# A fused MoE kernel: routing by VectorE's max and max-index, ranks from bf16 matmuls, and the scatter of one expert pair woven into the gather of the next

### What does this kernel compute?

```python
def hierarchical_moe(x, ...):            # 512 tokens, 4 groups of 8 experts, top-2 in the best group
    g_prob = softmax(xf @ w_group + b_group)
    g_sel = argmax(g_prob); g_w = g_prob[g_sel]
    e_logits = (xf @ w_expert + b_expert)[group g_sel]           # 8 of 32
    top_p, top_i = top_k(softmax(e_logits), 2)
    gate = g_w * top_p / sum(top_p)
    ...
    # per assignment of a token to an expert, e being the expert:
    y[token] += ((silu(xs @ w_gate[e]) * (xs @ w_up[e])) @ w_down[e]) * gate
```

### Which lines change?

In the routing the group logits are padded from 4 to 8 columns with very negative biases. VectorE's max (the eight largest of a row) and max-index find the group, logits outside it get a large negative penalty, and the same two operations find the two experts. Two one-hot matrices in bf16 go into the rank matmuls, 56 in place of 28, with bf16 constants. The 0/1 slot matrix of the first pair is made right after the ranks; ranks are now counted from one. The gates are computed after that, and the shifted ranks and the pass count after the first gathered rows are stored. In the pairs, the transposition of the slot matrix comes right after up and waits for the silu only; a scatter tile of the pair before stands ahead of each group of twelve gather matmuls, the hidden rows are turned after the second group, and VectorE adds four tiles, stores half of the gathered rows, and does so again. ScalarE stores the hidden rows ahead of the turned matrix. The last pair of a stage keeps its scatter in one piece.

```diff
-    cols["iota"] = np.broadcast_to(np.arange(CAP), (P, CAP))
-    cols["prio"] = np.broadcast_to(EPG - np.arange(EPG), (P, EPG))
+    cols["iota1"] = np.broadcast_to(1 + np.arange(CAP), (P, CAP))
+    cols["index"] = np.broadcast_to(np.arange(NE), (P, NE))
...
-        cols[f"b_route{l}"] = on_every_row(np.concatenate([i["moe_b_group"][l], i["moe_b_expert"][l]]))
+        no = np.zeros((D, NGP - NG), np.float32)
+        cols[f"w_route{l}"] = weight_tiles(np.concatenate([i["moe_w_group"][l], no, i["moe_w_expert"][l]], 1))
+        no = np.full(NGP - NG, -LARGE, np.float32)
...
+        self.onehot = k.arena[:, 9216:9344].bitcast(BF16).rearrange("p (i c e) -> p i c e", i=NT, c=2)
...
-    def gather(self, pe, sg, g):
+    def gather(self, pe, sg, g, scattered=None, hidden=None):
 
         k = self.k
         pe.wait_ge(sg.chosen, g + 1)
+        if scattered is not None:
+            self.scatter_ready(pe, sg, scattered)
         for half in range(2):
             bank = k.banks[half]
             for a in range(4):
                 c = 4 * half + a
+                if scattered is not None:
+                    self.scatter_one(pe, sg, scattered, c)
                 for i in range(NT):
                     for j, part in enumerate(self.parts):
                         mm = pe.matmul(bank[:, a * P:(a + 1) * P], part[:, i, c * P:(c + 1) * P], self.S[:, i, :],
                                        start=i == j == 0, stop=i == NT - 1 and j == 2)
-            mm.then_inc(sg.x_full, 1)
+                if a == 3:
+                    mm.then_inc(sg.x_full, 1)
+                if c == 1 and hidden is not None:
+                    self.turn_hidden(pe, sg, hidden)
...
-        pe.wait_ge(sg.hid, g + 1)
+        pe.wait_ge(sg.silu, g + 1)
...
+    def scatter_one(self, pe, sg, g, j):
+
+        k = self.k
+        i, n = j // 2, j % 2
+        pe.wait_ge(sg.sc_added, 8 * g + j + 1)
+        pe.matmul(k.banks[6 + n], self.turned[:, i, :], self.y[:, 0, n, :], start=True, stop=False)
+        pe.matmul(k.banks[6 + n], self.turned[:, i, :], self.y[:, 1, n, :], start=False,
+                  stop=True).then_inc(sg.sc_full, 1)
+
+    def scatter(self, pe, sg, g):
+        self.scatter_ready(pe, sg, g)
         for j in range(8):
-            i, n = j // 2, j % 2
-            pe.wait_ge(sg.sc_added, 8 * g + j + 1)
-            pe.matmul(k.banks[6 + n], self.turned[:, i, :], self.y[:, 0, n, :], start=True, stop=False)
-            pe.matmul(k.banks[6 + n], self.turned[:, i, :], self.y[:, 1, n, :], start=False,
-                      stop=True).then_inc(sg.sc_full, 1)
...
+    def add_scattered(self, dve, sg, g, tiles=range(8)):
+        k = self.k
+        for j in tiles:
             i, n = j // 2, j % 2
...
         bank, free = k.R.fill()
         pe.wait_ge(k.R.free, free)
         pe.wait_ge(self.routed, self.routed0 + 1)
         for i in range(NT + 1):
             for j in range(min(i + 1, NT)):
-                mm = pe.matmul(bank[:, i * NE:(i + 1) * NE], k.c("supper") if j == i else k.c("ones"),
-                               self.member[:, j, :], start=j == 0, stop=j == min(i, NT - 1))
+                for choice in range(2):
+                    mm = pe.matmul(bank[:, i * NE:(i + 1) * NE], k.supper16 if j == i else k.ones16,
+                                   self.onehot[:, j, choice, :], start=j == choice == 0,
+                                   stop=j == min(i, NT - 1) and choice == 1)
         mm.then_inc(k.R.full, 1)
 
...
             self.gate_up(pe, sg, g, wait, w, alone, free_first=not first)
-            if not first:
+            self.turn(pe, sg, g)
+            if last:
+                self.turn_hidden(pe, sg, g)
                 self.scatter(pe, sg, g - 1)
-            self.turn(pe, sg, g)
-            self.turn_hidden(pe, sg, g)
-            if not last:
-                self.gather(pe, sg, g + 1)
+            else:
+                self.gather(pe, sg, g + 1, None if first else g - 1, g)
             self.down(pe, sg, g, wait, w, alone)
...
+            self.store_hidden(act, sg, g, alone)
             self.store_turned(act, sg, g, alone)
-            self.store_hidden(act, sg, g, alone)
             self.store_down(act, sg, g)
...
+        narrow_sum(k, dve, logits, NGP + NE, 64)
         link(dve.tensor_tensor(logits, logits, bias, ALU.add))
-        groups, experts = logits[:, :, 0:NG], logits[:, :, NG:NG + NE]
-
-        link(dve.tensor_reduce(t["gmax"], groups, AX.X, ALU.max))
-        dve.tensor_tensor(t["gdiff"], groups, spread(t["gmax"], NG), ALU.subtract).then_inc(self.rexp, 1)
-        self.first_of(link, dve, groups, t["gmax"], t["geq"], t["gtop"], t["group"], NG)
-
-        link(dve.tensor_tensor(t["spreadl"], experts.rearrange("p a (g e) -> p a g e", g=NG),
-                               spread(t["group"], EPG), ALU.mult))
-        link(dve.tensor_reduce(t["el"], t["spreadl"].rearrange("p a g e -> p a e g"), AX.X, ALU.add))
-
-        link(dve.tensor_reduce(t["m1"], t["el"], AX.X, ALU.max))
-        self.first_of(link, dve, t["el"], t["m1"], t["eq"], t["top"], t["one1"], EPG)
-        link(dve.scalar_tensor_tensor(t["el2"], t["one1"], -3.0e38, t["el"], ALU.mult, ALU.add))
-        link(dve.tensor_reduce(t["m2"], t["el2"], AX.X, ALU.max))
-        self.first_of(link, dve, t["el2"], t["m2"], t["eq"], t["top"], t["one2"], EPG)
-        dve.tensor_tensor(t["ediff"], t["m2"], t["m1"], ALU.subtract).then_inc(self.rexp, 1)
+        groups, experts = logits[:, :, 0:NGP], logits[:, :, NGP:NGP + NE]
+
+        def step(i, ins):
+            ins.then_inc(k.dlink.sem, 1)
+            k.dlink.n += 1
+            if i == NT - 1:
+                dve.wait_ge(k.dlink.sem, k.dlink.n)
+
+        for i in range(NT):
+            step(i, dve.max(t["gmax"][:, i, :], groups[:, i, :]))
+        for i in range(NT):
+            step(i, dve.max_index(gat[:, i, :], t["gmax"][:, i, :], groups[:, i, :]))
+        dve.tensor_tensor(t["gdiff"], groups[:, :, 0:NG], t["gmax"][:, :, 0:1].broadcast_to([P, NT, NG]),
+                          ALU.subtract).then_inc(self.rexp, 1)
+        link(dve.tensor_tensor(t["penalty"], index[:, 0:NG].unsqueeze(1).broadcast_to([P, NT, NG]),
+                               gat[:, :, 0:1].broadcast_to([P, NT, NG]), ALU.not_equal))
+        link(dve.tensor_scalar(t["penalty"], t["penalty"], -LARGE, None, ALU.mult))
+        link(dve.tensor_tensor(t["masked"].rearrange("p a (g e) -> p a g e", g=NG),
+                               experts.rearrange("p a (g e) -> p a g e", g=NG), spread(t["penalty"], EPG), ALU.add))
+        for i in range(NT):
+            step(i, dve.max(t["emax"][:, i, :], t["masked"][:, i, :]))
+        for i in range(NT):
+            step(i, dve.max_index(eat[:, i, :], t["emax"][:, i, :], t["masked"][:, i, :]))
+        dve.tensor_tensor(self.onehot, index.unsqueeze(1).unsqueeze(1).broadcast_to([P, NT, 2, NE]),
+                          spread(eat[:, :, 0:2], NE), ALU.is_equal).then_inc(self.routed, 1)
+        dve.wait_ge(self.routed, self.routed0 + 1)
+        one1, one2 = self.onehot[:, :, 0, :], self.onehot[:, :, 1, :]
+        link(dve.tensor_tensor(self.member, one1, one2, ALU.add))
+        dve.tensor_tensor(t["ediff"], t["emax"][:, :, 1:2].rearrange("p a b -> p (a b)"),
+                          t["emax"][:, :, 0:1].rearrange("p a b -> p (a b)"), ALU.subtract).then_inc(self.rexp, 1)
+
+        bank, full = k.R.empty()
+        dve.wait_ge(k.R.full, full)
+        ranks = bank[:, 0:NT * NE].rearrange("p (a e) -> p a e", a=NT)
+        link(dve.scalar_tensor_tensor(self.rank[:, 0, :, :], ranks, 1.0, self.member, ALU.add, ALU.mult))
+        self.choose(dve, self.main, self.l * PAIRS, 0, 0, alone=True)
+        link(dve.tensor_reduce(t["cmax"], bank[:, NT * NE:(NT + 1) * NE], AX.X, ALU.max))
+        dve.sem_inc(k.R.free, 1)
 
         dve.wait_ge(self.rexpd, self.rexpd0 + 2)
...
-        def by_group(dst, v):
-            ins = None
-            for g in range(NG):
-                ins = dve.tensor_tensor(dst[:, :, g * EPG:(g + 1) * EPG], v,
-                                        t["group"][:, :, g:g + 1].broadcast_to([P, NT, EPG]), ALU.mult)
-                if g < NG - 1:
-                    ins.then_inc(k.dlink.sem, 1)
-                    k.dlink.n += 1
-            return ins
-
-        link(by_group(self.gates, t["g8"]))
-        link(by_group(self.member, t["m8"]))
-        dve.sem_inc(self.routed, 1)
-
-        bank, full = k.R.empty()
-        dve.wait_ge(k.R.full, full)
-        ranks = bank[:, 0:NT * NE].rearrange("p (a e) -> p a e", a=NT)
-        link(dve.scalar_tensor_tensor(self.rank[:, 0, :, :], ranks, 1.0, self.member, ALU.add, ALU.mult))
-        link(dve.tensor_reduce(t["cmax"], bank[:, NT * NE:(NT + 1) * NE], AX.X, ALU.max))
-        link(dve.tensor_scalar(self.rank[:, 0, :, :], self.rank[:, 0, :, :], -1.0, None, ALU.add))
+        link(dve.tensor_tensor(self.gates, one1, spread(t["gate1"], NE), ALU.mult))
```

(81 more changed lines are left out.)

### Where does the old version spend its time?

How to read it: one execution, slowest core, us unless ns; L and a number is a source line. 1 busy time by engine, 2 the same in 40 slices (tenths; PEclk the granted TensorE clock), 3 DMA queues, 4 the chain that set the end, 5 groups by cost and what they waited for, 6 DMA issues and landing times.

```text
span 2765.8 us, 30860 instructions
## 1 busy us (share of the span) xinstructions
PE 2561.3 (93%) x12528; PEld 1370.6 (50%) x12528; DVE 859.6 (31%) x1543; ACT 530.5 (19%) x1050; POOL 250.6 (9%) x193
## 2 busy tenths in 40 slices
PE   7999899997999999978899899999999799999996
PEld 3445445544444444434874585454654354444443
DVE  2243410213222233245543562062111322222233
ACT  1121200212111111133221321191011201111111
POOL 0013200002000000002540452000000200000000
PEclk9999999998999999999999899999999899999998
DMA  4210203113999999830002001002302179999994
GB/s 204 92 61 31 107 32 150 61 40 161 381 383 386 386 386 386 360 132 36 1 31 81 11 1 61 31 1 107 152 31 91 61 290 378 373 385 386 386 386 185
DMA packets 35713, 498.12 MB, mean 180 GB/s; under 512 B 3888, under 2 KB 3888, under 8 KB 5808
## 3 DMA queue, kind: packets, MB, share of 16 engines
q1 hardware_dynamic: 34944, 494.35, 43.8%
q0 software_dynamic: 688, 2.62, 0.2%
HBM read 494.86 MB, written 2.10 MB: 180 GB/s over the span
## 4 chain that ended last, share of the span: by engine, by line
PE 86%; DVE 8%; ACT 3%; issue 2%; POOL 1%; DMA 0%; PEldq 0%; DVEq 0%; PEld 0%; ACTq 0%; POOLq 0%
PE bank L882 16%; PE bank L657 10%; PE bank L901 8%; PE bank L1961 8%; PE bank L841 6%; PE bank L1413 6%; PE bank L2045 4%; PE bank L435 4%; PE bank L1971 3%; PE bank L912 3%; DVE h L939 2%; PE bank L420 2%; PE bank L461 2%; PE bank L1465 2%; PE bank L913 1%
## 5 line engine op out<-in xcount | busy, mean ns | idle before, releaser
L882 PE MATMUL bank<-weights,arena 128*64 128x512 f32 x2048 | 445.0, 592 | 1.6 <-DVE arena L920 1.6
L882 PEld LDWEIGHTS bank<-weights,arena 128*64 128x64 f32 x2048 | 146.9, 137 | 293.1 <-issue 291.2
L657 PE MATMUL bank<-weights,arena 128*128 128x512 f32 x640 | 276.2, 593 | 3.4 <-ACT arena L532 1.4
L901 PE MATMUL bank<-weights,arena 128*64 128x512 f32 x1024 | 226.8, 595 | 2.7 <-ACT arena L963 2.7
L1961 PE MATMUL bank<-arena,weights 128*128 128x512 f32 x512 | 225.5, 596 | 0.8 <-DVE arena L2467 0.8
L657 PEld LDWEIGHTS bank<-weights,arena 128*128 128x128 f32 x640 | 121.3, 190 | 155.7 <-issue 150.2
L841 PE MATMUL bank<-arena 128*128 128x128 bf16 x3072 | 181.0, 221 | 6.3 <-DVE arena L811 6.3
L841 PEld LDWEIGHTS bank<-arena 128*128 128x128 bf16 x3072 | 178.3, 99 | 6.9 <-issue 6.5
L939 DVE TENSOR_TENSOR h<-h,bank 128x512 f32<-128x512 f32 x256 | 164.7, 685 | 24.9 <-PE bank L913 23.4
L1413 PE MATMUL bank<-arena,weights 128*128 128x512 f32 x384 | 167.2, 593 | 1.1 <-DVE arena L333 1.1
L1961 PEld LDWEIGHTS bank<-arena,weights 128*128 128x128 f32 x512 | 96.1, 191 | 114.5 <-issue 113.4
(11 more groups left out here) (367 smaller groups left out, 2885.0 us busy)
## 6 DMA issues: line engine op xcount, KB each, us to landing
weights<-in_moe_w_gate SPq DMA_DIRECT2D x64, 2048.0 KB, 11.3
weights<-in_moe_w_up SPq DMA_DIRECT2D x64, 2048.0 KB, 11.0
weights<-in_moe_w_down SPq DMA_DIRECT2D x64, 2048.0 KB, 11.0
weights<-in_od_w_in SPq DMA_DIRECT2D x11, 2048.0 KB, 8.1
weights<-in_ev_w_in SPq DMA_DIRECT2D x8, 2048.0 KB, 18.0
weights<-in_xa_wk SPq DMA_DIRECT2D x4, 2048.0 KB, 9.2
weights<-in_xa_wq SPq DMA_DIRECT2D x4, 2048.0 KB, 11.7
weights<-in_xa_wv SPq DMA_DIRECT2D x4, 2048.0 KB, 15.6
```

The source lines that it names most:

```text
L657: mm = pe.matmul(bank, t[:, i * P:(i + 1) * P], w[:, c % 4, n * 512:(n + 1) * 512], start=c == 0, stop=c == len(tiles) - 1)
L882: mm = pe.matmul(bank[e * CAP:(e + 1) * CAP, :], self.xsT[:, c, e * CAP:(e + 1) * CAP], wt[:, c, :], start=c == 0, stop=c == KD - 1)
L901: mm = pe.matmul(k.banks[4 + n][e * CAP:(e + 1) * CAP, :], self.hT[:, m, e * CAP:(e + 1) * CAP], wt[:, m, n * 512:(n + 1) * 512], start=m ...
```

### What were the times without the change?

| | before |
|---|---|
| median of 3 | 2768.23 us |
| profiled execution | 2767.66 us, span 2765.8 us, granted clock 0.969 |
| TensorE (PE) busy | 2561.3 us, 93% |
| VectorE (DVE) busy | 859.6 us, 31% |
| ScalarE (ACT) busy | 530.5 us, 19% |
| GpSimd (POOL) busy | 250.6 us, 9% |
| DMA, 700 to 1180 us (in the first expert stage) | 380 GB/s, share 0.92 |
| granted clock, 700 to 1180 us | 1.00 |
| granted clock, 646 to 656 us (in the first routing) | 0.50 |

### Did it help?

New time over old: 0.9745, so faster.

The kernel after takes 2698.28 us (median of 4, 2696.68 to 2699.45) against 2768.81 us: ratio 0.9745, 95% interval 0.9728 to 0.9762. That is 70.5 us less where 43 were forecast.

What follows compares the result with a forecast made beforehand. TensorE was taken to set the time in both expert stages. Savings of 27 us from the pairs and 16 us from the two routings sum to 43 us, giving 2725 us, range 2702 to 2748.

Steps and rivals of the forecast that it cites:

- The step that failed in the weave: Scatter inside the expert pairs: idle time goes, saving about 0.95 us a pair, in 14 pairs of each layer 27 us.
- The mechanism: Scatter: every tile waits for VectorE's add of two tiles before (685 ns); twelve gather matmuls between tiles (0.7 us) cover it.
- 0.6 us a tile of TensorE's own: Scatter: 4.9 us remain after the idle goes, 0.6 us a tile with partly uncovered weight loads, expected to stay.
- the limit for closest packing: Expert pairs: were every matmul packed at its closest start distance, the saving would be 2 us a pair.
- The step that failed in the routing: Routing: selection, rank matmuls and last wait together save about 8 us a layer, 16 us for both.
- The selection with max and max-index and the gates off the path: Routing: sixteen operations at about 0.15 us replace the selection and the gates leave the path, about 5 us less.
- The removed -1, shifted ranks and pass count: Routing, last wait before the first gather (3.15 us): these operations leave it, 2 us less.
- The rank matmuls: Routing, 6.15 us at half clock: they double in number and halve in price or better, 0 to 3 us less.
- The weight loads from memory: Expert stages: loads run beside TensorE, which sets the time; no size given.
- VectorE's eight adds and two stores: Expert pairs: this moved VectorE work, about 7 us, fits into the 10 us of gather and scatter.
- The way to a slower kernel: Gather/scatter switches uncover whole weight loads: 0.3 us more a tile, 1 us lost a pair, 2780 us; chance of slower 0.04.

### Why the prediction had the right sign and too small a size

**What it said, and the main cause.** It forecast 2725 us (2702 to 2748), 43 us less; measured were 2698.28 us, 70.5 us less, just under the range. The main cause of the gain is the scatter, whose tiles TensorE no longer has to hold back until a bank is free. Before, its tiles went over two PSUM banks in turn, and each bank's round trip (from the start of its two matmuls, over VectorE's add, to the start of the next two) took 1.51 us, so TensorE spent 0.757 us on a tile. Woven between groups of twelve gather matmuls (the weave) a tile takes 0.56 us, because its bank is free long before. With this new order in the pairs alone, and the old routing, the kernel took 2720.81 us, 47.8 us less than the 2768.62 us of the kernel before on that chip. With only the transposition of the slot matrix moved ahead of the scatter and nothing woven it took 2768.64 us, nothing less. With nothing woven but four banks for the scatter in place of two it took 2707.32 us, 61.3 us less: the banks were what TensorE waited for.

**The step that failed in the weave: 0.95 us a pair where 1.56 us were measured.** The mechanism was named rightly (a tile waits for the add of two tiles before). The term was mis-sized. I took the idle times that the timeline lists in one scatter as all there was to win, and read the rest as 0.6 us a tile of TensorE's own. The sum itself was wrong too: I wrote 0.4 + 3 x 0.18 = 0.94 us, but the rows list 0.40, 0.18 and 0.18, 0.76 us. Summed rightly, the same reasoning would have forecast still less. But the ends of matmuls are modelled, and a matmul that was held back begins with an uncovered weight load and shows a longer duration (0.50 us against 0.39 in a free run), so part of the waiting stood inside the busy rows. The distance between starts says it: 0.757 us a tile before, 0.56 in the weave, 0.46 in a free run. The block of 5.81 us became eight tiles of 4.42 us in all, so 1.39 us came from here; the rest up to 1.56 us came from transpositions and gather matmuls that now stand closer. Over 28 pairs the missing 0.6 us are 17 us. Another 3.9 us stood in no term: the first and the last pair of each stage were put at nothing, and each gained 1.0 us. The 2 us that the prediction named as the limit for closest packing was the nearer number: with nothing woven and four banks the pair took 1.84 us less (32.82 - 30.98).

**The step that failed in the routing: 8 us a layer where 9.98 and 12.80 were measured.** The selection with max and max-index and the gates off the path were put at 5 us; the traces show 4.2 us in layer 0 and 5.0 us in layer 1. The removed -1, shifted ranks and pass count were put at 2 us, and the wait between ranks and gather fell from 3.15 to 1.32 us, 1.8 us. These two terms came out. The rank matmuls were put at 0 to 3 us, and went from 6.15 to 0.92 us, 5.2 us: this is the term that failed. I had reasoned that twice the number at half the price, or somewhat less, would win little at half clock; with f32 ranks put back alone the kernel took 2707.8 us, 9.5 us more for two layers, at the same granted clock of 0.50. The first gather behind them had no term: it took 0.7 us more in layer 0 (7.62 to 8.35) and 0.8 us less in layer 1 (7.68 to 6.92), by how much of it ran at the clock of 0.50. An f32 matmul with 32 columns cost 6.15 / 14 = 0.44 us, a bf16 one 0.92 / 28 = 0.03 us. The bf16 weight loads of these rows last 104 ns and the f32 ones 333 ns, two for each matmul.

The Trainium skill, "TensorE: Matmul & The Clock Gate", section "Weight-path perf modes — Fast Weight Load (FWL) and DoubleRow", says that the fast weight load is on by itself when 128 weights are loaded and the type is not FP32, and that it wins where the moving side is short. The 104 ns against 333 ns agree with its direction; how much of the 5.2 us is the load and how much the two records of an f32 matmul, no run here separates.

**What held.** The weight loads from memory did not become the limit: with the period at 31.26 us TensorE was busy 438.93 of 440 us, and they moved 403 GB/s with a share of 0.97. VectorE's eight adds and two stores did fit between. The way to a slower kernel, that each switch between bf16 gather and f32 scatter uncovers a weight load on both sides, exists in small and on one side: 0.56 us a tile in the weave against 0.46 in a free run, 0.1 and not 0.3 us, and each tile still gained 0.2 us. Twelve gather matmuls behind a tile took 0.65 us, no more than the 0.68 us of twelve in one block.

**What stays open.** The selection was not put back alone; its 4 to 5 us a layer are read from the two traces. Four banks together with the new routing were not run: 2707.32 less the 22.5 us of the routing would be 2685 us, an estimate that takes the two parts to add up. In the kernel with four banks the loads moved 407 GB/s with a share of 0.98 from 700 to 1140 us, so how far a further gain on TensorE would reach is open too.

### What carries over to other kernels?

Read a producer and consumer that alternate over two banks by the distance between starts (here 1.51 us for a bank's round trip), not by the idle that a profile lists; the difference to a free run (0.46 us a tile) is what is to be won. It can be won by putting other work of the same engine between the tiles (47.8 us here) or by more banks (61.3 us here, with nothing moved); count the free banks first. For small matmuls over 0/1 data, try the type first: twice as many in bf16 took 0.92 us where f32 took 6.15.

### What did the runs show of the hardware that was not expected?

VectorE's adds back to back started every 0.60 us (eight in 4.87 us, the last one lasting 0.69), although a single one shows 0.69 us.

The max operations were cheaper than the 0.15 us assumed: four MAX8 on 8 elements 0.37 us, on 32 elements 0.47 us. The max-index operations were as assumed: each is a load and a search, and the four started 0.14 us apart on 8 elements and 0.16 us on 32.

A small VectorE operation with two inputs in SBUF can be held until a subtraction of GpSimd ends: 1.77 us for a 128x16 subtraction at 636.99 us before, ending with GpSimd's last subtraction at 638.74 us. In the kernel after, in layer 1, the four MAX8 and the searches ran beside GpSimd at their usual length, and the hold that followed was 0.89 us:

```profile
2156.11 10.55 POOL L1258 TENSOR_TENSOR arena<-arena 128x1024 f32<-128x1024 f32 x5 [0.18 <-ACT arena L1083]
```

```profile
2164.72 0.37 DVE L1160 MAX8 arena<-arena 128x8 f32<-128x8 f32 x4
...
2165.81 0.89 DVE L1163 TENSOR_TENSOR arena<-arena 128x16 f32<-128x16 f32 x1
```

GpSimd's five subtractions end at 2166.66 us, and so does the held operation (2166.70). In layer 0 the hold fell on the bias addition (1.92 us) ahead of the searches, which is some 0.8 of the 2.8 us by which the second routing gained more than the first. In the other kernels with the old routing the 128x16 subtraction of layer 0 was held for 1.77 us too, and ended within 0.03 us of GpSimd's last one. What holds it was not tried: no run here moves or leaves out GpSimd's work.
